# Two w_mod tiles' rows ahead of layer 0's first w_o tile, and a last square summed by TensorE itself

**Trace summary.** The page is one execution under the profiler, slowest core; times in us unless marked ns, Lnnn a source line. Parts: engine busy times, 40 slices in busy tenths (PEclk is TensorE's granted clock), DMA queues, the critical chain, the costliest instruction groups (busy, mean ns, idle before and its releaser), DMA issues.

```text
span 720.9 us, 15291 instructions; the slowest of 8 cores (715.0 to 720.9 us)
## 1 busy us (share of the span) xinstructions
PE 665.6 (92%) x5336; PEld 641.6 (89%) x5336; DVE 391.1 (54%) x879; ACT 264.5 (37%) x565; POOL 26.3 (4%) x21
## 2 busy tenths in 40 slices
PE   2689998999999998999999899999999698999995
PEld 1579898999998998899999899999899598999995
DVE  1556766556666477356655531435446794564423
ACT  3433743433433344234343422115334453233212
POOL 0000000000000000000000000000026400000000
PEclk9989999999999999999999999999999999999998
DMA  8992313121231311232122395452374336567571
GB/s 214 329 320 79 115 31 118 60 96 60 81 117 32 116 60 59 90 120 83 62 89 85 125 311 212 134 183 85 103 255 151 116 118 209 191 219 218 191 232 30
DMA packets 27770, 99.12 MB, mean 137 GB/s; under 512 B 2992, under 2 KB 4656, under 8 KB 27568
## 3 DMA queue, kind: packets, MB, share of 16 engines
q1 hardware_dynamic: 27552, 95.51, 40.5%
q10 hardware_dynamic: 144, 2.63, 1.1%
HBM read 97.61 MB, written 0.52 MB: 136 GB/s over the span
## 4 chain that ended last, share of the span: by engine, by line
PE 71%; DVE 12%; issue 8%; ACT 5%; DMA 2%; DVEq 1%; SPq 1%; POOL 0%; ACTq 0%; POOLq 0%
PE pp L1530 15%; PE pp L1532 15%; PE pp L1531 15%; PE pp L1540 10%; PE pS L1667 2%; DMA xo<-xo_in 2%; PE pM L1568 2%; PE pS L1653 2%; PE pp L1678 2%; PE pS L1654 2%; PE pp L1679 1%; DVE mx L1421 1%; DVE hf L1158 1%; DVE cv L1203 1%; DVE ws L1146 1%
## 5 line engine op out<-in xcount | busy, mean ns | idle before, releaser
L1530 PE MATMUL pp<-hS,ws 128*128 128x256 f32 (+2 forms) x768 | 241.4, 314 | 4.0 <-POOL ws L836 2.5
L1532 PE MATMUL pp<-hS,ws 128*128 128x256 f32 (+2 forms) x768 | 238.3, 310 | 0.0
L1531 PE MATMUL pp<-hS,ws 128*128 128x256 f32 (+2 forms) x768 | 237.9, 310 | 0.0
L1530 PEld LDWEIGHTS pp<-hS,ws 128*128 128x128 f32 x768 | 145.3, 189 | 7.7 <-issue 7.6
L1531 PEld LDWEIGHTS pp<-hS,ws 128*128 128x128 f32 x768 | 145.7, 190 | 0.1
L1532 PEld LDWEIGHTS pp<-hS,ws 128*128 128x128 f32 x768 | 145.6, 190 | 0.0
L1146 DVE TENSOR_TENSOR ws<-raw,ws 128x1024 fp32r<-128x1024 f32 x46 | 56.0, 1220 | 18.0 <-ACT ws L851 17.9
L851 ACT ACTIVATE ws<-raw 128x1024 fp32r<-128x1024 f32 x50 | 52.8, 1056 | 22.7 <-PE pp L1532 22.7
L1007 ACT ACTIVATE tg<-pp 128x384 f32<-128x384 f32 (+2 forms) x48 | 18.4, 384 | 102.4 <-PE pp L1532 79.8
L1447 DVE TENSOR_TENSOR pt<-pS,pt 128x512 fp32r<-128x512 f32 (+1 forms) x56 | 31.4, 609 | 17.1 <-ACT pt L1064 17.1
L1530 PE MATMUL pp<-yS,ws 128*128 128x384 f32 (+1 forms) x128 | 39.9, 311 | 0.0
(11 more groups left out here) (202 smaller groups left out, 1084.5 us busy)
## 6 DMA issues: line engine op xcount, KB each, us to landing
raw<-wt SPq DMA_DIRECT2D x104, 512.0 KB, 4.5
mid<-wt SPq DMA_DIRECT2D x31, 512.0 KB, 5.6
more<-wt SPq DMA_DIRECT2D x29, 512.0 KB, 4.9
early<-wt SPq DMA_DIRECT2D x8, 512.0 KB, 20.5
xs<-xs_in SPq DMA_DIRECT2D x4, 642.0 KB, 9.8
x<-xs_in ACTq DMA_DIRECT2D x1, 2568.0 KB, 13.1
xo<-xo_in SPq DMA_DIRECT2D x4, 254.0 KB, 12.3
out<-h_own SPq DMA_DIRECT2D x2, 256.0 KB, 2.5
```

What stands on the lines that cost most here:

```text
L1530: pe.matmul(o, hi, a[:, 0, k, c], start=first, stop=False)
L1531: pe.matmul(o, hi, a[:, 1, k, c], start=False, stop=False)
L1532: last = pe.matmul(o, lo, a[:, 0, k, c], start=False, stop=end)
```

**Starting point.**

| | us |
|---|---|
| measured time, median of 3 (lowest to highest) | 721.9 (720.42 to 722.27) |
| profiled execution's own time | 722.48 |
| its span, slowest core (all cores) | 720.9 (715.0 to 720.9) |
| TensorE busy | 665.6 (92%) |
| VectorE busy | 391.1 (54%) |
| ScalarE busy | 264.5 (37%) |
| GpSimd busy | 26.3 (4%) |
| granted TensorE clock, mean of each core | 0.975 to 0.984 |

**Computes.**

```python
for l in range(DEPTH):
    mod_x = silu(c) @ w_mod[l] + b_mod[l]             # 1024 x 3072 each layer
    shift_x, scale_x, gate_x = split(mod_x, 3)        # the same from c_ctx for the context
    hx = rms_norm(x, norm_w[l]) * (1.0 + scale_x) + shift_x
    ...                                               # projections, convolution, attention
    m = sigmoid(g_a) * y_a + sigmoid(g_b) * y_b
    out_x = m @ w_o[l]
    x = x + gate_x * out_x                            # ctx likewise, in layer 0 only
return rms_norm(x, final_norm_w)                      # mean of x*x over the 1024 channels
```

**Patch.** In the plan of layer 0, `modulate(2)` stands between the last wb tile (with the splits of m) and the first w_o tile. It puts out two rows that otherwise stand between the second and the third w_o tile; the two rows that stood after the fourth w_o tile take their place there, and none stand after the fourth. The number of rows is the same. Since loads are issued in the order of use, these tiles' loads and buffers move in the list too.

In layer 1, VectorE no longer adds the square of the last channel tile to `acc`. TensorE multiplies the ones by `acc` with the first seven squares, and then by the last square as ScalarE left it in `tg`, both into the same sum in PSUM.

```diff
@@ -337,6 +337,8 @@
                     it += wb
                 if i < KT // 2 - 1:
                     modulate()
+            if layer == 0:
+                modulate(2)
             for j in range(KT):
                 it += self.tile("wo", layer, j)
                 if layer == 0:
@@ -1389,7 +1391,7 @@
-                        for j in range(max(t.i - 1, 1), t.i if t.i < KT - 1 else KT):
+                        for j in range(max(t.i - 1, 1), t.i if layer or t.i < KT - 1 else KT):
                             dve.wait_ge(sq_ready, sq_before(layer, j, c_) + 1)
                             if j > 1:
                                 dve.wait_ge(sq_added, added_before(layer, j - 1, c_) + 1)
@@ -1680,9 +1682,11 @@
                 elif kind == "final":
-                    pe.wait_ge(sq_added, added_before(1, KT, 0))
+                    pe.wait_ge(sq_added, added_before(1, KT - 1, 0))
                     pe.wait_ge(pt_lo, plan.rounds)
-                    pe.matmul(pS[:, 0:BLK], ones[:], acc[:, 0:BLK], start=True, stop=True)\
+                    pe.matmul(pS[:, 0:BLK], ones[:], acc[:, 0:BLK], start=True, stop=False)
+                    pe.wait_ge(sq_ready, sq_before(1, KT - 1, 0) + 1)
+                    pe.matmul(pS[:, 0:BLK], ones[:], tg[:, (KT - 1) % 2, 0:BLK], start=False, stop=True)\
                         .then_inc(sum_done, 1)
```

**Estimate beforehand.** TensorE was taken to set the pace around both places, with one short wait at each. Minus 1.0 us and minus 0.45 us, about 1.5 us, from 721.9 gave 720.4 us, range 718.7 to 722.0.

**Outcome.** The kernel needs nearly the same time, 0.16% less.

The changed kernel takes 720.16 us (median of 19) beside 720.92 us for the kernel before (median of 19): a ratio of 0.9984, with a 95% interval of 0.9976 to 0.9992, or 1.2 us less (0.6 to 1.7). All ratios leave out executions in which the cores of one die were held at a lower clock than the others, so a ratio isn't the quotient of the two medians. In a second comparison on one chip it was 0.9983 (0.9972 to 0.9994). Two medians of a few executions differ by as much as the effect, so what follows is read from the traces, where the stretches around the change repeat to 0.02 us on all eight cores.

The account below looks back on a forecast made before the run.

Parts of the forecast that it names:

- two terms: Minus 1.0 us for the w_mod pair ahead of layer 0's first w_o tile; minus 0.45 us for the dropped last addition.
- The pair fills 1.0 of the 1.48 us: Layer 0's first w_o tile: two w_mod rows, about 1.01 us, run in TensorE's 1.48 us wait for VectorE's last split.
- About 0.45 us of waiting is left: Layer 0's first w_o tile: what remains of TensorE's 1.48 us wait, the last split still coming at the same time.
- The addition and one handover go, minus 0.45 us: Last sum of layer 1: without VectorE's addition, TensorE starts near 714.0 instead of 714.49, all on the path to the end.
- the product with `acc` would be over before the square: Last sum of layer 1: the product with acc is over when the product with the square starts, near 714.0.
- off the path: Last sum of layer 1: TensorE does one more small product, which was claimed not to lie on the path.
- What follows should shift forward by as much: Rest of w_o, context's tiles and layer 1's norm hang on TensorE and come 1.0 us earlier.
- The rival, rows waiting for their tiles: Rows after the second w_o tile load late; TensorE stands some two microseconds near 512 us; 723.3 us; held unlikely, slower 0.05.

**Why the prediction was right in its sum, and where its steps missed.**

The main cause of the gain is the filled wait. TensorE stood for VectorE's last split of m in the first w_o tile; with two w_mod rows ahead of that tile the wait shown by the profile went from 1.48 to 0.27 us, a pair of rows left the chain after the fourth w_o tile, and the last split reached the first statistics product of layer 1 in 34.84 in place of 36.04 us, on every core. That 1.20 us is the work moved into the wait: with the same products only added there, the stretch stayed at 36.05 us, and with four rows moved in place of two it fell to 34.00. The second gain is the last addition of VectorE, 0.51 us on every core. Layer 1 took 0.7 us of the 1.7 back on the average core, and the time fell by 1.2 us (0.6 to 1.7), to 720.16.

That the forecast of 720.4 us lies 0.2 us from it is in part luck. It was counted from 721.9 us, the median of three executions, and the median of 19 is 720.92, so the starting point was 1.0 us too high; and two terms that came out too small, 1.0 and 0.45 us for 1.20 and 0.51, stood against a loss in layer 1 that was put at nothing.

- "The pair fills 1.0 of the 1.48 us": right in mechanism, small in size. The split itself came when it did before, as forecast: 4.74 us after the last wb product on core 6 in both kernels. A pair costs 1.20 us of the stream and not the 1.01 that the chain shows for it, as the products around it start later too: the place was free at 500.45 us (the last wb product's start at 500.33 and its 0.12), the next tile started at 501.56, and its second product came another 0.10 late. The wait it fills holds 1.73 us: in the kernel before, core 4, the last product ahead of it started at 505.78, the next was due 0.175 later and started at 507.60, and the one behind came another 0.08 late.
- "About 0.45 us of waiting is left": 0.27 us shown, and 0.52 by the spacing of the starts (505.17 + 0.175 to 505.78, with 0.08 for the product after), near the forecast because both terms of it were small.
- "The addition and one handover go, minus 0.45 us": 0.51 us at the higher clock, 0.46 on a chip with a granted clock of 0.94. The step that the product with `acc` would be over before the square was wrong. That product waits for the addition of the square before the last and starts at 711.96 us, as the last square ends at 711.97; the product with the square starts behind it at 712.26. So the extra product isn't off the path, as the prediction had it: from the first product's start to the square root it is 0.78 us in place of 0.56, 0.22 more. The saving was still there, because the first product comes 0.73 us earlier after the last update of x (0.80 us in place of 1.53).
- "What follows should shift forward by as much": this held up to the first statistics product of layer 1 and failed behind it. From the statistics product to the last update of x, 10 of 16 cores took 170.9 to 171.3 us with the change, where 15 of 16 took 169.7 to 170.1 before. On four of the ten, GpSimd's operation on the low half of a weight tile went ahead of the seventh of VectorE's eight on h_own, the core's own normed tokens (the eight took 4.3 us in place of 2.2); on the other six the clock took 8.5 us of layer 1 (one minus the granted clock, summed over the stretch) in place of the 5.1 of 15 cores before. By the average of all cores' spans on one chip, 1.11 us of the 1.7 reached the end.
- The rival, rows waiting for their tiles so that the kernel takes 723.3 us, didn't come true. TensorE's list of waits near these rows shows no DMA.

Whether the change brings the loss in layer 1 about is not settled. On the 24 cores whose wait was left at 1.48 us (three executions), the longer h_own was never seen; on the 40 with the wait filled (five executions) it was on 20, four of them where nothing arrived earlier because the products were added and not moved. So an earlier arrival isn't what decides. The longer h_own was seen only with the wait filled; that the one brings about the other, 45 us later, is argued from these counts, and how, no run shows. A kernel in which GpSimd's operation can't meet h_own wasn't tried.

Of the meeting itself the Trainium skill, "SBUF — State Buffer", section "SBUF: two separate sides", says that VectorE and GpSimd share a pair of ports under an exclusive lock, which a VectorE operation with two inputs in SBUF needs too against a GpSimd operation that reads SBUF, that whichever starts first gets it for the whole instruction, and that the other is blocked. The traces agree on the blocking: the h_own operation beside GpSimd's 2.47 us took 2.45, where alone it takes 0.35.

Of the wait's size: the Trainium skill, "TensorE: Matmul & The Clock Gate", section "Part 2: What happens when you issue a matmul", says that the draining of one matmul overlaps the filling of the next. The trace agrees: products of 384 columns last 0.34 us and start every 0.175.

**What to carry to other kernels.**

Independent work of the waiting engine, placed ahead of the first instruction that must wait, is worth its whole cost up to the size of the wait, and the wait of a pipelined TensorE is to be measured between starts (1.73 us here), not from the end of the last product (1.48). An added copy of the same work at the same place is a cheap proof that a wait takes it. After a gain early in a long kernel, compare the later stretches core by core over more than one trace: here GpSimd's operation ahead of VectorE's on some cores, and the clock on others, took back 0.7 of 1.7 us, which no single pair of times would have shown.

**What the runs showed of the hardware.**

- GpSimd's operation starts 14.49 to 14.52 us after the statistics product on all 64 cores, amid VectorE's series, and still the two come out in two orders, which differ by 2.1 us on h_own (4.3 and 2.2) and by 1.2 us at the second square root of layer 1 (34.9 and 33.7).
- Between 540 and 700 us the clock took 5.1 us of TensorE's full speed on 15 of 16 cores before and 6.8 on one; with the change it took 3.4 us on three, 5.1 on seven and 8.5 on six. Ahead of that stretch the two programs differ by the place of two rows and the wait (1.48 or 0.27 us), 50 us earlier; that this brings it about isn't shown.
- On a chip that granted most cores a clock of 0.94, the kernel before took 738.68 us in place of 720.9. With only the last sum changed, the last split reached the statistics product there in the same 36.04 us, and the stretch behind took 187.2 to 188.3 us in place of 170.0: the 17 us came in layer 1, where the granted clock was 0.81 from 620 to 700 us.
